# A mixture-of-experts router on VectorE: experts ranked by pairwise comparison, and the largest count taken behind the first selection

## The chip, the cores and the metric

The program runs on one core of one Trainium2 chip, as one launch. Its time is the device time of that core in microseconds (us), given as the median of several runs. The profile comes from one more execution, taken by the hardware profiler, with a time of its own. A core has TensorE (PE in the profile, its weight loads PEld) for matrix products into PSUM, VectorE (DVE) and ScalarE (ACT) for work on SBUF and PSUM, GpSimd (POOL), and queues that issue DMA, here mostly that of SyncE (SP). The engines run on their own and wait for one another by semaphores.

## The reference

One step of a two-layer decoder over 320 tokens: 256 of a prompt and 64 of a sample group (8 sequences of 8). Each layer is attention, a norm, a mixture of experts (MoE), a norm and a gated addition. The change is in the choice of experts, which is this part of the reference (16 experts in 4 groups of 4, the best 2 of the best group):

```python
aff = jax.nn.sigmoid((t @ router_w).astype(F32))
sel = aff + router_b.astype(F32)
grp_score = lax.top_k(sel.reshape(-1, N_GROUPS, E_PER_GROUP), TOP_K)[0].sum(-1)
g = jnp.argmax(grp_score, axis=-1)
in_group = (jnp.arange(N_EXPERTS) // E_PER_GROUP)[None, :] == g[:, None]
_, idx = lax.top_k(jnp.where(in_group, sel, -jnp.inf), TOP_K)
gate = jnp.take_along_axis(aff, idx, axis=-1)
gate = gate / jnp.sum(gate, axis=-1, keepdims=True)
...
for e in range(N_EXPERTS):
    hdn = jax.nn.silu(t @ w_gate[e]) * (t @ w_up[e])
    out = out + combine[:, e:e + 1] * (hdn @ w_down[e])
```

`top_k` and `argmax` take the earlier of two equal values.

## The kernel before

The kernel is written by hand, one instruction stream for each engine; nothing is ordered by a scheduler, so what is written first on an engine runs first. On VectorE most steps of the router go through `link(...)`: the instruction raises a semaphore at its end and the engine waits for it, so that the next instruction sees its result. Steps without `link` follow one another with no wait between them.

Tokens lie on the 128 partitions, in three tiles (128, 128 and 64 tokens) side by side. All router values sit in a small tensor `G`, 14 rows of 48 numbers per partition (3 tiles by 16 experts); `g3(m)` is row m.

What runs in each layer, in order, around the change:

- Norm and router product. VectorE normalises the third tile (L2086, L2087), TensorE turns it (L711) and multiplies by the router weights (L928), ScalarE takes the sigmoid into `G` row 0 (L1623, L1624).
- Choice of experts, on VectorE, from L2132 to L2171. The bias is added (L2132). The sum of the two largest of each group of four is taken by maxima and minima of pairs (L2136 to L2143). `first_of_max` (L2147 to L2151) marks the first largest of a set: a maximum, a comparison, a product with falling codes, a maximum, a comparison. It runs three times: over the 4 groups, over the 16 experts with other groups masked out (L2157 to L2160), and again with the first choice masked out (L2163). Then come the 0/1 mask of the chosen experts in row 8 (L2167), the gate values (L2168), and sums over the tiles in row 11 (L2170, L2171), which raise `mask_ready`.
- Positions. TensorE counts, by products with a triangular matrix and with ones (L964 to L966), which place each token takes in its expert's list and how many tokens each expert has. It raises `pos_mm`. Meanwhile VectorE norms the gates (L2174 to L2176).
- Behind `pos_mm`, on VectorE: the counts go to `COUNT` as integers with the largest of them (L2178 to L2180, raising `dispatch_ready`); the places go to `WHERE`, -1 for a token that is not in the expert's list (L2182, L2184); `select` compares places with `WHERE` and writes `SEL`, a 0/1 matrix for expert 0 (L2216, raising `sel_ready`). Then gates and addresses are worked out (L2186 to L2195).
- TensorE loads the largest count from `COUNT` into a register (L983), waits for `sel_ready` and gathers the rows of expert 0 as a product with `SEL` (`pick_rows`, L974, 12 matmuls). A branch on the count (L986) leads to the sparse path, which is the one taken here: no expert has more than 128 tokens. ScalarE and GpSimd read the same count for the same branch.
- The expert loop on TensorE. For each of 16 experts: 16 matmuls by the gate weights (L1030) and 16 by the up weights (L1033), the next expert's rows (L974), turns of 128 by 128 (L1040, L1013), 16 matmuls by the down weights (L1051). Each pass begins with a register load of its count and a branch (L1060, L1061). An expert with more than 64 tokens takes a longer way.
- The weights of an expert are 6 MB, in three of six slots of a ring in SBUF. SP's queue issues their transfers (L429 gate and up in halves, L440 down), each behind a wait for TensorE to have finished with what lies in the slot. The transfers of the first two experts are issued before the router ends, as their slots are free by then.

## Time and profile before

| | |
|---|---|
| runs, median (lowest to highest of 3) | 1352.49 us (1351.63 to 1354.49) |
| profiled execution, its own time | 1350.7 us |
| its span in the trace | 1349.0 us |
| busy PE, PEld, DVE, ACT, POOL | 1207.3, 605.6, 518.7, 342.7, 126.5 us |
| mean granted clock of TensorE | 0.96 of full speed |
| moved by DMA | 364.32 MB, mean 270 GB/s |

The span lies 1.7 us below the profiled execution's time. A busy TensorE is not TensorE at its peak. The share of busy time is an average over stages with different limits: attention with paged keys (to about 330 us), output projection and router (to about 389 us), the experts of layer 0 (to about 645 us), the same for layer 1 (router about 944 to 1008 us, experts to about 1265 us). The chain that ended last is read back from the last instruction; "issue" in it is time in which the engine waited for nothing that the profile shows. Two instructions with no wait between them overlap, so the start of the next tells more than the end of the first.

### The profile page before, as it was taken

What the parts mean: (1) busy time and instruction counts of PE and PEld (TensorE: products, weight loads), DVE (VectorE), ACT (ScalarE), POOL (GpSimd) and SP (SyncE); (2) the same over time, 40 slices, a digit from 0 to 9 for tenths busy, and PEclk for the clock granted to TensorE, in tenths of its full rate; (3) what the DMA queues carried; (4) which work ended last, traced back from release to release, by engine and by line L of the source; (5) the groups of instructions that cost most, each with busy time, mean ns of one, the idle gap of its engine ahead of it and who ended that gap; (6) DMA issues with size and microseconds to landing.
All of it is one profiled execution on the core that took longest, in us unless ns stands there. A gap on an engine that the chain in (4) does not pass through costs nothing.

```text
span 1349.0 us, 21649 instructions
## 1 busy us (share of the span) xinstructions
PE 1207.3 (89%) x7359; PEld 605.6 (45%) x7360; DVE 518.7 (38%) x1050; ACT 342.7 (25%) x747; POOL 126.5 (9%) x240
## 2 busy tenths in 40 slices
PE   7999999998959999999799996888969999999774
PEld 3445666665533333333345454555443333333232
DVE  2011656564641111111671887444371111111274
ACT  1112444444012112111124143554211112112111
POOL 1111112110000000000521350000100000000100
PEclk9999999999969999999799998999979999999978
DMA  9964799967439799999735113337446989999720
GB/s 344 419 222 170 264 383 353 380 235 311 189 119 411 278 415 423 424 425 419 246 112 189 41 44 90 118 116 273 183 187 263 374 322 423 425 425 424 265 75 24
DMA packets 95074, 364.32 MB, mean 270 GB/s; under 512 B 14832, under 2 KB 31248, under 8 KB 73248
## 3 DMA queue, kind: packets, MB, share of 16 engines
q1 hardware_dynamic: 75760, 294.18, 55.8%
q0 software_dynamic: 16560, 60.39, 12.4%
q10 hardware_dynamic: 2688, 8.91, 1.7%
q8 instruction: 36, 0.59, 0.2%
q14 instruction: 30, 0.25, 0.1%
HBM read 341.48 MB, written 21.97 MB: 269 GB/s over the span
## 4 chain that ended last, share of the span: by engine, by line
PE 64%; DVE 9%; SPq 5%; DMA 5%; issue 4%; ACT 3%; POOL 0%; DVEq 0%; ACTq 0%; POOLq 0%
PE PS L1030 15%; PE PS L1051 8%; PE PS L974 7%; PE PS L1245 6%; PE PS L943 5%; PE PS L1185 4%; PE PS L833 4%; DMA ring<-in_moe_w_up 3%; SPq L385 3%; PE PS L887 3%; SPq L485 2%; PE PS L846 2%; PE PS L1013 2%; PE PS L1040 1%; PE PS L1033 1%
## 5 line engine op out<-in xcount | busy, mean ns | idle before, releaser
L1030 PE MATMUL PS<-ring,QKV 128*64 128x512 f32 (+1 forms) x512 | 229.4, 597 | 5.9 <-ACT QKV L1495 3.8
L1033 PE MATMUL PS<-ring,QKV 128*64 128x512 f32 (+1 forms) x512 | 229.3, 596 | 0.0
L1495 ACT ACTIVATE QKV<-PS 128x512 f32<-128x512 f32 (+4 forms) x180 | 94.9, 527 | 358.3 <-PE PS L1051 106.1
L1030 PEld LDWEIGHTS PS<-ring,QKV 128*64 128x64 f32 (+1 forms) x512 | 71.4, 141 | 149.8 <-issue 148.2
L1051 PE MATMUL PS<-ring,QKV 128*64 128x512 f32 (+1 forms) x512 | 123.8, 598 | 0.2
L974 PE MATMUL PS<-X,QKV 128*64 128x512 f32 x432 | 103.8, 617 | 3.1 <-DVE QKV L2216 3.1
L2225 DVE TENSOR_TENSOR QKV<-QKV,PS 64x512 f32<-64x512 f32 (+1 forms) x32 | 21.7, 679 | 212.1 <-ACT QKV L1654 212.1
L2230 DVE COPY QKV<-PS 64x512 f32<-64x512 f32 (+1 forms) x32 | 22.2, 693 | 186.4 <-PE PS L1051 186.4
L744 PE MATMUL PS<-ring,XT 128*128 128x512 f32 (+1 forms) x320 | 87.7, 489 | 0.0
L1495 ACT ACTIVATE KP<-PS 128x512 f32<-128x512 f32 (+1 forms) x114 | 64.5, 579 | 80.2 <-PE PS L833 50.7
L1185 PE MATMUL PS<-ring,XT 128*64 128x256 f32 (+1 forms) x256 | 76.8, 532 | 6.5 <-ACT XT L1495 6.5
L1245 PE MATMUL PS<-ring,XT 128*64 128x256 f32 (+3 forms) x320 | 76.4, 440 | 1.5 <-DVE QB L2351 1.5
L1495 ACT ACTIVATE XT<-PS 128x512 f32<-128x512 f32 (+2 forms) x120 | 47.8, 452 | 112.2 <-PE PS L711 57.6
L1654 ACT ACTIVATE QKV<-PS 64x512 f32<-64x512 f32 (+1 forms) x32 | 18.9, 591 | 221.7 <-PE PS L1033 221.7
L1033 PEld LDWEIGHTS PS<-ring,QKV 128*64 128x64 f32 (+1 forms) x512 | 71.5, 141 | 7.8 <-issue 7.7
L943 PE MATMUL PS<-ring,XT 128*128 128x512 f32 (+1 forms) x256 | 70.1, 488 | 3.0 <-issue 3.0
L833 PE MATMUL PS<-C,ring 128*128 128x128 f32 x528 | 70.0, 279 | 2.2 <-DVE QB L1978 2.2
L1051 PEld LDWEIGHTS PS<-ring,QKV 128*64 128x64 f32 (+1 forms) x512 | 37.7, 140 | 63.8 <-issue 63.8
L678 POOL DMA_INDIRECT QKV<-places,IDX x12 | 12.9, 1074 | 537.3 <-DMA places<-QKV 534.2
L833 PEld LDWEIGHTS PS<-C,ring 128*128 128x128 f32 x528 | 58.9, 142 | 9.1 <-issue 8.1
L974 PEld LDWEIGHTS PS<-X,QKV 128*64 128x64 f32 x432 | 32.5, 142 | 66.0 <-issue 62.7
L744 PEld LDWEIGHTS PS<-ring,XT 128*128 128x128 f32 (+1 forms) x320 | 41.0, 163 | 46.6 <-issue 41.6
(325 smaller groups left out, 1507.2 us busy)
## 6 DMA issues: line engine op xcount, KB each, us to landing
ring<-in_moe_w_gate SPq DMA_DIRECT2D x64, 1024.0 KB, 11.6
ring<-in_moe_w_up SPq DMA_DIRECT2D x64, 1024.0 KB, 13.7
ring<-in_moe_w_down SPq DMA_DIRECT2D x32, 2048.0 KB, 12.8
...
```

The lines of the kernel that those rows point to most:

```text
L385: return sp.value_load(pt_sb[0:1, bass.ds(b * NPAGE + j, 1)], min_val=0, max_val=pool_pages - 1)
L744: ins = pe.matmul(PS[p0:p1, banks[u % 4], 0:c1 - c0], XT[:, k, t0:t0 + rows], wt[:, k, c0:c1], start=(k == 0), stop=(k == KD - 1))
L833: ins = pe.transpose(PS[:, (2 * j + half) % 4, k * 128:(k + 1) * 128], kpage[:, j, (4 * half + k) * 128:(4 * half + k + 1) * 128], ident)
L887: ins = pe.matmul(PS[32 * t:32 * t + 32, 6, 256:512], AT[0:keys, j, 32 * t:32 * t + 32], v, start=(j == 0), stop=(j == NPAGE))
L943: ins = pe.matmul(PS[p0:p1, 4 + u % 4, 0:c1 - c0], XT[:, k, t0:t0 + rows], w[:, k, c0:c1], start=(k == 0), stop=(k == KD - 1))
L974: ins = pe.matmul(PS[64 * half:64 * half + 64, bank, :], SEL[:, par, t, places:places + 64], X[:, t, 512 * half:512 * half + 512], start=( ...
L1030: ins = pe.matmul(PS[0:m, 0, :], XE[:, k, 0:m], wg[:, k, :], start=(k == 0), stop=(k == KD - 1))
L1033: ins = pe.matmul(PS[p1:p1 + m, 1, :], XE[:, k, 0:m], wu[:, k, :], start=(k == 0), stop=(k == KD - 1))
L1051: ins = pe.matmul(PS[p1 * half:p1 * half + m, 6 + half, :], MHT[:, 0, k, 0:m], wd[:, k, 512 * half:512 * half + 512], start=(k == 0), stop ...
L1185: ins = pe.matmul(PS[p0:p1, 6 - j, 0:c1 - c0], XT[:, k, t0:t0 + rows], wg[:, k, c0:c1], start=(k == 0), stop=(k == KD - 1))
L1245: ins = pe.matmul(PS[p0:p1, B_BANK[n], 0:c1 - c0], XT[:, k, t0:t0 + rows], wt[:, k, c0:c1], start=(k == 0), stop=(k == KD - 1))
L1495: ins = act.activation(dst, src, ACT.Copy) if scale is None else \
```

## The change

Three things are changed, in both layers, since the router is shared.

First, the choice of experts. Each group's score is the largest of the six sums of two of its values. Then `beaten` compares four values with one another in one pass: for each value, how many are larger (four places), and how many are equal and earlier (four more, by a product with a new constant `earlier`). A sum over these eight places is the value's rank. This is done for the 4 groups (`GROUP_BEATEN`) and for the 4 experts in each group (`BEATEN`), both in a part of `QKV` that is free at that time. Eight times the group's rank is added to the expert's rank, so that the chosen experts are those with rank 0 and 1, and the mask is a comparison with 2.

Second, the places count from 1 in place of 0 (the constant `place`), so a token that is not in the list has 0 in `WHERE` and the subtraction of 1 is left out.

Third, the order behind `pos_mm`: `WHERE` and `select` come first on VectorE, and the counts with the largest of them behind. On TensorE the first `pick_rows` comes ahead of the wait for `dispatch_ready` and the load of the count.

```diff
-    put("expcode", np.broadcast_to(NE - np.arange(NE), (P, NE)))
-    put("grpcode", np.broadcast_to(NG - np.arange(NG), (P, NG)))
+    put("earlier", np.broadcast_to(np.arange(4)[None] < np.arange(4)[:, None], (P, 4, 4)))
...
-    put("place", np.broadcast_to(np.arange(128), (P, 128)))
+    put("place", np.broadcast_to(np.arange(1, 129), (P, 128)))
...
+        BEATEN = QF[:, 1024:1408].rearrange("p (g e c) -> p g e c", g=12, e=4)
+        GROUP_BEATEN = QF[:, 1408:1504].rearrange("p (t g c) -> p t g c", t=3, g=4)
         XE = QF[:, 2048:3072].rearrange("p (k n) -> p k n", k=KD)
         YS = (QF[:, 6144:7168], QF[:, 8192:9216])
         YOUT = QF[:, 6144:9216].rearrange("p (t n) -> p t n", t=3)
@@ -979,10 +980,10 @@
                 return ins
 
             def experts(layer):
+                pe.wait_ge(*at(f"sel_ready{layer}", 1))
+                pick_rows(layer, 0, 0, 4).then_inc(S(f"rows_mm{layer}"), 1)
                 pe.wait_ge(*at(f"dispatch_ready{layer}", 1))
                 most = pe.value_load(COUNT[0:1, NE:NE + 1], min_val=0, max_val=TOK)
-                pe.wait_ge(*at(f"sel_ready{layer}", 1))
-                pick_rows(layer, 0, 0, 4).then_inc(S(f"rows_mm{layer}"), 1)
                 with pe.If(most < 129):
                     for name in ("first_picked", "gate_up_mm", "ht_mm", "y_mm"):
                         pe.sem_inc(S(f"{name}{layer}"), PER_LAYER[name + "#"])
@@ -2126,63 +2127,58 @@
                 ve.memset(G[:, 0, :], 1.0).then_inc(S(f"aff_ones{layer}"), 1)
                 ve.wait_ge(*at("stored", 96 if layer == 0 else 96 + 144))
                 link(ve.memset(MH[:, 0, :], 0.0))
-                link(ve.memset(WHERE[:, 3 * NE:], -1.0))
+                link(ve.memset(WHERE[:, 3 * NE:], 0.0))
                 ve.wait_ge(*at(f"aff{layer}", 1))
                 ve.wait_ge(*at("router_b_landed", 16))
                 link(ve.tensor_tensor(g3(1), g3(0), G[:, 13, 0:NE].unsqueeze(1).to_broadcast([P, 3, NE]), ALU.add))
                 s4 = G[:, 1, :].rearrange("p (g e) -> p g e", g=12)
-                hi = G[:, 2, 0:24].rearrange("p (g e) -> p g e", g=12)
-                lo = G[:, 2, 24:48].rearrange("p (g e) -> p g e", g=12)
-                ve.tensor_tensor(hi, s4[:, :, 0::2], s4[:, :, 1::2], ALU.max)
-                link(ve.tensor_tensor(lo, s4[:, :, 0::2], s4[:, :, 1::2], ALU.min))
-                top, second, third = G[:, 3, 0:12], G[:, 3, 12:24], G[:, 3, 24:36]
-                ve.tensor_tensor(top, hi[:, :, 0], hi[:, :, 1], ALU.max)
-                ve.tensor_tensor(second, hi[:, :, 0], hi[:, :, 1], ALU.min)
-                link(ve.tensor_tensor(third, lo[:, :, 0], lo[:, :, 1], ALU.max))
-                link(ve.tensor_tensor(second, second, third, ALU.max))
-                link(ve.tensor_tensor(top, top, second, ALU.add))
-
-                def first_of_max(values, code, mx, out, w):
-
-                    link(ve.tensor_reduce(mx, values, AX.X, ALU.max))
-                    link(ve.tensor_tensor(out, values, mx.unsqueeze(2).to_broadcast([P, 3, w]), ALU.is_equal))
-                    link(ve.tensor_tensor(out, out, code, ALU.mult))
-                    link(ve.tensor_reduce(mx, out, AX.X, ALU.max))
-                    link(ve.tensor_tensor(out, out, mx.unsqueeze(2).to_broadcast([P, 3, w]), ALU.is_equal))
-
+
+                def beaten(out, values, n):
+
+                    other = values.unsqueeze(2).to_broadcast([P, n, 4, 4])
+                    own = values.unsqueeze(3).to_broadcast([P, n, 4, 4])
+                    earlier = cst("earlier").rearrange("p (e c) -> p e c", e=4).unsqueeze(1).to_broadcast([P, n, 4, 4])
+                    ve.tensor_tensor(out[:, :, :, 0:4], other, own, ALU.is_gt)
+                    link(ve.tensor_tensor(out[:, :, :, 4:8], other, own, ALU.is_equal))
+                    link(ve.tensor_tensor(out[:, :, :, 4:8], out[:, :, :, 4:8], earlier, ALU.mult))
+
+                pairs = G[:, 2:4, :].rearrange("p m n -> p (m n)")[:, 0:72].rearrange("p (g c) -> p g c", g=12)
+                ve.tensor_tensor(pairs[:, :, 0:2], s4[:, :, 0::2], s4[:, :, 1::2], ALU.add)
+                ve.tensor_tensor(pairs[:, :, 2:4], s4[:, :, 0:2], s4[:, :, 2:4], ALU.add)
+                ve.tensor_tensor(pairs[:, :, 4:5], s4[:, :, 0:1], s4[:, :, 3:4], ALU.add)
+                link(ve.tensor_tensor(pairs[:, :, 5:6], s4[:, :, 1:2], s4[:, :, 2:3], ALU.add))
+                group_score = G[:, 4, 0:12].rearrange("p (t g) -> p t g", t=3)
+                link(ve.tensor_reduce(G[:, 4, 0:12], pairs, AX.X, ALU.max))
+                beaten(GROUP_BEATEN, group_score, 3)
+                beaten(BEATEN, s4, 12)
+                group_rank, rank = G[:, 4, 12:24], G[:, 5, :].rearrange("p (g e) -> p g e", g=12)
+                ve.tensor_reduce(group_rank.rearrange("p (t g) -> p t g", t=3), GROUP_BEATEN, AX.X, ALU.add)
+                link(ve.tensor_reduce(rank, BEATEN, AX.X, ALU.add))
+                link(ve.scalar_tensor_tensor(rank, group_rank.unsqueeze(2).to_broadcast([P, 12, EG]), 8.0, rank,
+                                             ALU.mult, ALU.add))
                 mx = G[:, 12, 0:3]
-                grp = G[:, 4, 0:12]
-                first_of_max(top.rearrange("p (t g) -> p t g", t=3), cst("grpcode").unsqueeze(1).to_broadcast([P, 3, NG]), mx,
-                             grp.rearrange("p (t g) -> p t g", t=3), NG)
-                link(ve.tensor_scalar(G[:, 4, 12:24], grp, -1.0, BIG, ALU.add, ALU.mult))
-                sel4 = G[:, 5, :].rearrange("p (g e) -> p g e", g=12)
-                link(ve.tensor_tensor(sel4, s4, grp.unsqueeze(2).to_broadcast([P, 12, EG]), ALU.mult))
-                link(ve.tensor_tensor(sel4, sel4, G[:, 4, 12:24].unsqueeze(2).to_broadcast([P, 12, EG]), ALU.add))
-                code = cst("expcode").unsqueeze(1).to_broadcast([P, 3, NE])
-                first_of_max(g3(5), code, mx, g3(6), NE)
-                link(ve.scalar_tensor_tensor(g3(5), g3(6), -3.0 * BIG, g3(5), ALU.mult, ALU.add))
-                first_of_max(g3(5), code, mx, g3(7), NE)
                 upto = G[:, 11, 0:48]
-                ve.tensor_tensor(upto[:, 0:NE], G[:, 6, 0:NE], G[:, 7, 0:NE], ALU.add)
-                link(ve.tensor_tensor(g3(8), g3(6), g3(7), ALU.add))
+                ve.tensor_scalar(upto[:, 0:NE], G[:, 5, 0:NE], 2.0, None, ALU.is_lt)
+                link(ve.tensor_scalar(g3(8), g3(5), 2.0, None, ALU.is_lt))
                 link(ve.tensor_tensor(g3(9), g3(8), g3(0), ALU.mult))
                 link(ve.memset(G[NS:P, 8, 32:48], 0.0))
                 link(ve.tensor_tensor(upto[:, NE:2 * NE], G[:, 8, 0:NE], G[:, 8, NE:2 * NE], ALU.add))
                 ve.tensor_tensor(upto[:, 2 * NE:48], upto[:, NE:2 * NE], G[:, 8, 2 * NE:48], ALU.add)\
                   .then_inc(S(f"mask_ready{layer}"), 1)
                 t0, t1 = g3(1), g3(2)
+                ve.tensor_scalar(g3(6), g3(5), 0.0, None, ALU.is_equal)
+                ve.tensor_scalar(g3(7), g3(5), 1.0, None, ALU.is_equal)
                 link(ve.tensor_reduce(mx, g3(9), AX.X, ALU.add))
                 link(ve.reciprocal(mx, mx))
                 link(ve.tensor_tensor(g3(10), g3(9), mx.unsqueeze(2).to_broadcast([P, 3, NE]), ALU.mult))
                 ve.wait_ge(*at(f"pos_mm{layer}", 1))
+                link(ve.scalar_tensor_tensor(WHERE[:, 0:3 * NE].rearrange("p (e t) -> p t e", t=3),
+                                             PS[:, 3, 0:48].rearrange("p (t e) -> p t e", t=3), 1.0, g3(8),
+                                             ALU.add, ALU.mult))
+                select(layer, 0, 0)
                 ve.tensor_copy(COUNT[0:1, 0:NE], PS[0:1, 3, 48:48 + NE])
                 link(ve.tensor_reduce(G[0:1, 12, 8:9], PS[0:1, 3, 48:48 + NE], AX.X, ALU.max))
                 ve.tensor_copy(COUNT[0:1, NE:NE + 1], G[0:1, 12, 8:9]).then_inc(S(f"dispatch_ready{layer}"), 1)
-
-                link(ve.scalar_tensor_tensor(t1, PS[:, 3, 0:48].rearrange("p (t e) -> p t e", t=3), 1.0, g3(8),
-                                             ALU.add, ALU.mult))
-                link(ve.tensor_scalar(WHERE[:, 0:3 * NE].rearrange("p (e t) -> p t e", t=3), t1, -1.0, None, ALU.add))
-                select(layer, 0, 0)
                 ve.tensor_tensor(t0, g3(6), g3(10), ALU.mult)
                 link(ve.tensor_tensor(t1, g3(7), g3(10), ALU.mult))
                 ve.tensor_reduce(GATES[:, 0, :], t0, AX.X, ALU.add)
```

The order of the instructions at three places shows what is moved. A name in it is the tensor that is written, then those that are read; the shape is partitions by elements; a bracket holds the semaphores that the instruction waits for.

VectorE before, the choice among 16 experts, from the mask of the groups to the masking of the first choice (`vector_chain` is the semaphore of `link`):

```order
L2157 TENSOR_SCALAR G<-G 128x12 [waits vector_chain]
L2159 TENSOR_TENSOR G<-G 128x48 [waits vector_chain]
L2160 TENSOR_TENSOR G<-G 128x48 [waits vector_chain]
L2147 TENSOR_REDUCE G<-G 128x3 [waits vector_chain]
L2148 TENSOR_TENSOR G<-G 128x48 [waits vector_chain]
L2149 TENSOR_TENSOR G<-G,C 128x48 [waits vector_chain]
L2150 TENSOR_REDUCE G<-G 128x3 [waits vector_chain]
L2151 TENSOR_TENSOR G<-G 128x48 [waits vector_chain]
L2163 SCALAR_TENSOR_TENSOR G<-G 128x48 [waits vector_chain]
```

Every one of these waits for the one before. VectorE now, from the group scores to the mask (`QKV` holds `BEATEN` and `GROUP_BEATEN`, `C` the constant `earlier`):

```order
L2151 TENSOR_REDUCE G<-G 128x12 [waits vector_chain]
L2141 TENSOR_TENSOR QKV<-G 128x12x4 [waits vector_chain]
L2142 TENSOR_TENSOR QKV<-G 128x12x4
L2143 TENSOR_TENSOR QKV<-QKV,C 128x12x4 [waits vector_chain]
L2141 TENSOR_TENSOR QKV<-G 128x48x4 [waits vector_chain]
L2142 TENSOR_TENSOR QKV<-G 128x48x4
L2143 TENSOR_TENSOR QKV<-QKV,C 128x48x4 [waits vector_chain]
L2155 TENSOR_REDUCE G<-QKV 128x12 [waits vector_chain]
L2156 TENSOR_REDUCE G<-QKV 128x48
L2157 SCALAR_TENSOR_TENSOR G<-G 128x48 [waits vector_chain]
L2161 TENSOR_SCALAR G<-G 128x16 [waits vector_chain]
L2162 TENSOR_SCALAR G<-G 128x48
```

The shapes are those of the results: the two sums L2155 and L2156 read 96 and 384 elements. Fewer instructions stand in a row, some of them without a wait, and three of them have 192 elements.

VectorE before, behind the product of the positions (`pos_mm`), up to the selection and what follows it:

```order
L2178 CAST COUNT<-PS 1x16 [waits pos_mm#,vector_chain]
L2179 TENSOR_REDUCE G<-PS 1x1
L2180 CAST COUNT<-G 1x1 [waits vector_chain]
L2182 SCALAR_TENSOR_TENSOR G<-PS,G 128x48
L2184 TENSOR_SCALAR QKV<-G 128x3x16 [waits vector_chain]
L2216 TENSOR_TENSOR QKV<-C,QKV 128x384 [waits vector_chain]
L2186 TENSOR_TENSOR G<-G 128x48
```

VectorE now, at the same place (L2212 is the selection):

```order
L2175 SCALAR_TENSOR_TENSOR QKV<-PS,G 128x3x16 [waits pos_mm#,vector_chain]
L2212 TENSOR_TENSOR QKV<-C,QKV 128x384 [waits vector_chain]
L2179 CAST COUNT<-PS 1x16
L2180 TENSOR_REDUCE G<-PS 1x1
L2181 CAST COUNT<-G 1x1 [waits vector_chain]
L2182 TENSOR_TENSOR G<-G 128x48
```

The three steps on the counts have moved behind the selection, and the step of 48 elements that subtracted 1 is gone.

TensorE before, from the last product of the positions to the turn of the first rows (`TENSOR_LOAD` is the load of the largest count, `ISA` belongs to it):

```order
L966 MATMUL PS<-G,C 128x16
L983 TENSOR_LOAD COUNT [waits dispatch_ready#,pt_evac#]
L983 ISA x2
L974 MATMUL PS<-X,QKV 64x512 [waits sel_ready#]
L974 MATMUL PS<-X,QKV 64x512 x5
L986 COMPARE_AND_BRANCH
L1013 MATMUL PS<-C,QKV 128x128 [waits rows_evac#]
```

TensorE now:

```order
L967 MATMUL PS<-G,C 128x16
L975 MATMUL PS<-X,QKV 64x512 [waits sel_ready#,pt_evac#]
L975 MATMUL PS<-X,QKV 64x512 x5
L986 TENSOR_LOAD COUNT [waits dispatch_ready#]
L986 ISA x2
L987 COMPARE_AND_BRANCH
L1014 MATMUL PS<-C,QKV 128x128 [waits rows_evac#]
```

The load of the count has moved from ahead of the first `pick_rows` to behind it; the branch stood behind it already.

## Rows read from the trace of the kernel before

**Rows 1.** The page: the chain that ended last, its shares by engine.
```profile
PE 64%; DVE 9%; SPq 5%; DMA 5%; issue 4%; ACT 3%; POOL 0%; DVEq 0%; ACTq 0%; POOLq 0%
```

**Rows 2.** The chain of layer 0, 366 to 480 us: start, us, what.
```profile
379.00 0.22 DVE G L2132
...
385.60 0.19 DVE G L2171
...
385.83 0.66 PE PS L964 x2
...
387.40 0.16 DVE COUNT L2178
...
388.22 0.57 DVE QKV L2216
...
388.84 5.41 PE PS L974 x12
...
403.69 2.58 PE PS L974 x12
...
407.61 3.59 PE PS L1051 x16
411.20 0.42 PE PS L1030
```

**Rows 3.** The same chain in layer 1, 1003 to 1030 us.
```profile
1004.83 0.18 DVE G L2171
...
1008.06 4.93 PE PS L974 x12
...
1024.14 2.58 PE PS L974 x12
```

**Rows 4.** Timeline, 370 to 392 us: start, us, engine, line, operation, out<-in.
```profile
379.24 0.18 DVE L2136 TENSOR_TENSOR G<-G 128x24 f32<-128x24 f32 x1
379.34 0.18 DVE L2137 TENSOR_TENSOR G<-G 128x24 f32<-128x24 f32 x1
...
382.27 0.21 DVE L2148 TENSOR_TENSOR G<-G 128x48 f32<-128x48 f32 x1
382.51 0.21 DVE L2149 TENSOR_TENSOR G<-G,C 128x48 f32<-128x48 f32 x1
...
388.69 0.20 DVE L2186 TENSOR_TENSOR G<-G 128x48 f32<-128x48 f32 x1
388.81 0.20 DVE L2187 TENSOR_TENSOR G<-G 128x48 f32<-128x48 f32 x1
```

**Rows 5.** VectorE's groups by shape: count, busy us, mean ns, idle before.
```profile
L2216 DVE TENSOR_TENSOR QKV<-C,QKV 128x384 f32<-128x384 f32 x34 | 19.0, 559 | 26.0 <-issue 25.9
...
L2040 DVE TENSOR_REDUCE small<-QB 128x8 f32<-128x1024 f32 x2 | 2.4, 1220 | 0.5 <-ACT QB L1599 0.5
...
L2109 DVE TENSOR_TENSOR X<-X,SM 128x512 f32<-128x512 f32 x4 | 4.3, 1064 | 0.1
...
L2147 DVE TENSOR_REDUCE G<-G 128x3 f32<-128x48 f32 x4 | 0.8, 203 | 0.1
```

**Rows 6.** SP's queue, 340 to 680 us: start, us, the transfer it issued.
```profile
367.11 0.33 SPq L440 DMA_DIRECT2D ring<-in_moe_w_down  x1
401.26 0.34 SPq L429 DMA_DIRECT2D ring<-in_moe_w_gate  x1
```

**Rows 7.** Busy time by stretch; last three: granted clock, DMA share, GB/s.
```profile
376.00:401.00 25.00, 15.53 (x69) 7.80 (x69) 10.03 (x54) 4.07 (x8) 0.97 (x2) 0.63 0.15 53
...
470.00:640.00 170.00, 168.65 (x797) 61.78 (x796) 31.46 (x48) 32.09 (x58) 0.00 (x0) 1.00 1.00 416
```

**Rows 8.** What TensorE waited for, 388 to 660 us: total us, times, longest.
```profile
PE PS L1030 <- DMA ring<-in_moe_w_up: 1.2, 2, 0.8
```

**Rows 9.** The same view, 640 to 700 us.
```profile
PE PS L1134 <- issue: 3.8, 1, 3.8
```

**Rows 10.** Timeline, 390 to 412 us; the bracket: idle before, and its end.
```profile
393.54 0.56 DVE L2216 TENSOR_TENSOR QKV<-C,QKV 128x384 f32<-128x384 f32 x1 [2.57 <-issue]
```

2 lines of the change are left out of this document (1 added, 1 removed).

## The prediction

> **What bounds the kernel now.** I read the chain that ended last first. TensorE holds 64% of it and VectorE 9% [rows 1], so VectorE's work counts only where it stands alone in the chain. The router is such a place: in layer 0 every step of the choice of experts is a link of the chain, from L2132 at 379.00 to L2171 at 385.60 us; then come TensorE's three products of positions (L964, 385.83), VectorE again from L2178 (387.40) through the selection (L2216, 388.22), and the first gather of rows (L974, 388.84) [rows 2]. In layer 1 the same: from L2171 to L974 it takes 1008.06 - 1004.83 = 3.23 us, against 388.84 - 385.60 = 3.24 us in layer 0 [rows 2, 3]. So from the first step of the choice to the first gather 9.84 us pass in each layer, with nothing else in the chain.
>
> The second question is whether the expert loop behind the router starts earlier if the router ends earlier. The weights of two experts are ordered before; SP's queue issues nothing between 367.11 and 401.26 us, and then the gate weights of the third expert, when TensorE has used the first half of the first expert's [rows 6]. Over 376 to 401 us the DMA engines are busy for 0.15 of the time, while over 470 to 640 us they are busy all of it at 416 GB/s (in these rows the last three numbers are granted clock, DMA share and GB/s, the second is TensorE's busy time) [rows 7]. In that later stretch TensorE is busy for 168.65 of 170 us, and in the whole loop it waits 1.2 us for weights [rows 7, 8]. So the loop is fed by a stream that TensorE itself starts: gather, first expert, freed slot, transfers. If the gather comes earlier by some time, all of it does.
>
> **Part 1, the ranking.** First the price of a step on VectorE. Linked steps of 48 elements start 0.24 us apart (L2148, L2149), for 0.21 us of work; steps without a wait start 0.10 us apart at 24 elements (L2136, L2137) and 0.12 us at 48 (L2186, L2187) [rows 4]. Size costs 1.04 ns an element: 384 elements take 559 ns against 0.21 us for 48, and a sum or maximum over 1024 takes 1220 ns against 203 ns over 48 [rows 4, 5]. So a linked step costs 0.24 us at 48 elements, 0.20 at 12 or 16, 0.39 at 192, and a reduction of 72 0.26 and of 384 0.58; a step without a wait 0.09 at 12 or 16, 0.27 at 192, 0.17 at 96.
>
> The chain before takes 6.60 us from the start of L2132 to that of L2171. The new one to the same point: the bias 0.24; four sums of pairs, three without a wait and one linked, 0.10 + 0.10 + 0.09 + 0.20 = 0.49; the maximum over 72 elements 0.26; the comparison of the groups 0.12 + 0.24 + 0.24 = 0.60; that of the experts 0.27 + 0.39 + 0.39 = 1.05; the two sums 0.17 + 0.58 = 0.75; the addition of the ranks 0.24; the two masks 0.09 + 0.24 = 0.33; the gate values, a small memset and the first sum over tiles as before, 0.24 + 0.15 + 0.20 = 0.59 (the memset taken between the two prices of a small step). Sum 4.55, so **2.05 us less**. The largest single doubt is whether the new access patterns (values repeated along an inner dimension, results in blocks of four) run at one element per step: the nearest slow row is the gated addition L2109, which reads with a stride and takes 1064 ns for 512 elements, some 2 ns an element [rows 5]. At that price the 192-element steps cost 0.6 us more, the reductions 0.5 and the group steps 0.1, and 0.85 us are left. I take 1.04 ns, since the selection L2216, which also repeats a value along its inner dimension, pays that.
>
> One rule speaks against the sum. The row shows a step without a wait starting 0.10 us behind the one before it, not 0.2 [rows 4]. The Trainium skill (VectorE: DVE Perf Modes, The DRAIN you can't avoid) says that leaving out the semaphore between operations gains nothing, since each waits for the pipeline to empty anyway. By that rule the seven steps without a wait would cost their whole work, 0.21 us where I count 0.12, and the gain would be 7 x 0.09 = 0.6 us less in each layer, 4.1 us in all in place of 5.3; these rows do not bear it out for such small operations.
>
> **Part 2, behind the positions.** From L2178 to L2216 the three count steps, the addition and the subtraction take 388.22 - 387.40 = 0.82 us [rows 2]. Now one addition with a product of 48 elements stands there: 0.24 us. So **0.58 us less**. The comparisons for rank 0 and 1 are written ahead of the wait for the positions and cost nothing: with the sum, reciprocal and product that stood there they take about 1.0 us from L2171 on, and the positions come at 387.40, which is 1.80 us behind it [rows 2]. If that cover were gone, they would cost 0.24.
>
> **Part 3, TensorE's order.** The gather no longer waits for the load of the count, but that load was hidden: the gather starts 0.05 us after the selection ends at 388.79 (388.22 + 0.57) [rows 2]. So nothing is gained. The load and the branch now stand behind 5.41 us of matmuls [rows 2]. The count is written 0.4 us after the selection, and a load with branch costs VectorE less than half of 2.57 us, in which it does two of each and starts a loop [rows 10]. In the loop the same pair stands behind the 16 matmuls of L1051, and the next expert's first matmul starts at 411.20, the moment they end (407.61 + 3.59) [rows 2]: there it is hidden behind 3.59 us. I take nothing. ScalarE and GpSimd need the count only after the gather; VectorE's second selection, at 393.54 [rows 10], is wanted by the second gather at 403.69 [rows 2].
>
> **Sum.** 2.05 + 0.58 = 2.63 us in each layer, **5.3 us** in the two. Against the profiled execution's 1350.7 us that is 1345.4; the median of the runs stands 1.8 us higher, so I forecast **1347.2 us**.
>
> **Rivals.**
>
> *The clock shifts the gain about.* From 376 to 401 us the mean granted clock is 0.63 [rows 7], between the two levels of 1.2 and 2.4 GHz: TensorE idles in the router, the clock falls, and it rises somewhere in the gather or the first expert. From the first gather to the second it takes 403.69 - 388.84 = 14.85 us in layer 0 and 1024.14 - 1008.06 = 16.08 us in layer 1, for the same work [rows 2, 3]. That is 1.23 us of luck in each layer, and the shift can move each to either side. With both like layer 0 the gain is 6.5 us (1346.0), with both like layer 1 4.1 us (1348.4). This widens the forecast and has no sign.
>
> *The new steps cost more than their count says*: 2 ns an element, or no overlap of steps without a wait (0.09 us for each of seven). With the first alone a layer gains 0.85 + 0.58 = 1.43, in all 2.9 us: 1349.6. With both, 1.43 - 0.6 = 0.8 in a layer, 1.7 us in all: 1350.8. For it: no row has blocks of four. Against: all small rows here lie on one line.
>
> *The weight stream sets the end.* If transfers, and not TensorE, paced the loop, an earlier start would end in a longer wait for the last weights: 1352.5, no change. For it: the DMA engines are full from 470 to 640 us [rows 7]. Against: the stream stands still for 34 us before and is started by TensorE [rows 6], so it starts earlier too.
>
> *Slower: TensorE stalls at the load behind the gather.* If its queue does not run on past the load and branch until the gather is done, and the code behind the branch comes late, the turn of the first rows waits. The longest such gap is 3.8 us, behind the end of the loop, where TensorE waits for nothing shown [rows 9]. At that price in each layer, less 0.6 us for ScalarE's copy beside it, 3.2 us are lost against 2.63 gained: 1352.5 + 1.1 = 1353.6. It decides from 2.63 us of exposed stall on. Against: the branch stood behind the gather before, and only the load is new there.
>
> **How the numbers follow.** The forecast with its play of the clock (1346.0 to 1348.4) has 0.75; the dearer steps 0.15, half of that within 0.2% of the time before; the stream 0.05; the stall 0.05, of which 0.03 ends slower by more than 0.2%. A difference of 0.2% (2.7 us) is about what a measurement of this kernel can tell from no change; it lies at 1349.8. So faster by more than that 0.84, within it 0.13, slower 0.03. Range: the clock's ends widened by 1.4 us, the half width of the runs before, 1344.6 to 1349.8; the rest of the dear steps, the stream and the stall are left out.
>
> **What would show it.** On VectorE, L2133 (the bias) to the last sum of tiles at about 4.6 us, with steps of 192 elements of 0.36 us and the sum over 384 of about 0.56. From the positions' end to the gather about 0.95 us in place of 1.5. The first gather 9.84 - 2.63 = 7.2 us behind the bias step. No gap on TensorE between the gather's end and the turn beyond ScalarE's copy. SP's queue restarting earlier by the same 2.6 us, give or take the clock. Wrong would be: steps of 192 elements at 0.5 us; a new idle time of TensorE at the turn; or the expert loops growing by what the router lost.

## The result, and the profile after

| | before | after |
|---|---|---|
| median (lowest to highest of 6 runs) | 1352.49 (1351.08 to 1355.55) | 1343.24 (1341.54 to 1344.92) |
| ratio, 95% interval | | 0.9928 (0.9914 to 0.9942) |
| profiled execution, its span | 1350.7, 1349.0 | 1343.07, 1341.4 |

The changed kernel is 9.25 us faster; 5.3 had been forecast, and the time lies 1.4 us below the range. The same program was set against the kernel before three more times, on three chips, with 5.6, 7.1 and 5.9 us less. So two things need a cause: the gain that is always there, and what makes it 9.25 here.

The page after, the chain's shares by engine, against [rows 1]:

```profile
PE 66%; DVE 12%; ACT 5%; DMA 4%; issue 3%; DVEq 0%; POOL 0%; ACTq 0%; SPq 0%; POOLq 0%
```

The shares don't show the gain: VectorE's even rose from 9 to 12%, as the two chains do not run through the same work (the queue SPq holds 5% of the one and 0% of the other). The timeline of the router does (after, layer 0: start, us, engine, line, operation, out<-in; the bracket is the idle time before):

```profile
377.72 0.21 DVE L2133 TENSOR_TENSOR G<-G 128x48 f32<-128x48 f32 x1 [3.07 <-issue]
...
378.07 0.18 DVE L2147 TENSOR_TENSOR G<-G 128x24 f32<-128x24 f32 x1
378.16 0.17 DVE L2148 TENSOR_TENSOR G<-G 128x12 f32<-128x12 f32 x1
...
379.33 0.36 DVE L2141 TENSOR_TENSOR QKV<-G 128x192 f32<-128x192 f32 x1
379.60 0.35 DVE L2142 TENSOR_TENSOR QKV<-G 128x192 f32<-128x192 f32 x1
379.99 0.36 DVE L2143 TENSOR_TENSOR QKV<-QKV,C 128x192 f32<-128x192 f32 x1
380.38 0.25 DVE L2155 TENSOR_REDUCE G<-QKV 128x12 f32<-128x96 f32 x1
380.55 0.54 DVE L2156 TENSOR_REDUCE G<-QKV 128x48 f32<-128x384 f32 x1
...
382.26 0.17 DVE L2166 TENSOR_TENSOR G<-G 128x16 f32<-128x16 f32 x1
...
384.05 0.22 DVE L2175 SCALAR_TENSOR_TENSOR QKV<-PS,G 128x48 f32<-128x48 f32 x1 [0.87 <-PE PS L967]
384.31 0.56 DVE L2212 TENSOR_TENSOR QKV<-C,QKV 128x384 f32<-128x384 f32 x1
...
385.01 4.27 PE L975 MATMUL PS<-X,QKV 128*64 128x512 f32 x12 [1.07 <-DVE QKV L2212]
...
389.98 0.66 PE L1014 MATMUL PS<-C,QKV 128*128 128x128 f32 x4 [0.69 <-ACT QKV L1496]
...
396.41 0.34 SPq L430 DMA_DIRECT2D ring<-in_moe_w_gate  x1
```

From the bias to the last sum over tiles: 382.26 - 377.72 = 4.54 us, where it was 6.60 [rows 2]. From the bias to the gather: 385.01 - 377.72 = 7.29 us, against 9.84 [rows 2]. SP's queue restarts 11.40 us behind the gather (396.41 - 385.01), against 401.26 - 388.84 = 12.42 us [rows 2, 6]. The chain of layer 1 says the same of the router (start, us, what):

```profile
995.42 0.22 DVE G L2133
...
1001.75 0.23 DVE QKV L2175
1002.00 0.57 DVE QKV L2212
1002.71 4.35 PE PS L975 x12
...
1016.51 2.58 PE PS L975 x12
```

Here too 7.29 us from bias to gather, and then 13.80 us to the second gather, against 16.08 [rows 3]. That second difference is TensorE's clock. Busy time by stretch, before (us, then busy time and instructions of PE, PEld, DVE, ACT, POOL; then granted clock, DMA share, GB/s):

```profile
388.80:394.40 5.60, 5.39 (x12) 1.28 (x12) 2.45 (x12) 0.13 (x1) 0.00 (x0) 0.50 0.15 47
394.80:403.60 8.80, 7.65 (x38) 3.35 (x40) 0.00 (x0) 0.66 (x2) 0.00 (x0) 1.00 0.16 38
1008.00:1012.00 4.00, 3.94 (x10) 1.24 (x12) 1.93 (x12) 0.00 (x0) 0.00 (x0) 0.50 0.00 0
1012.60:1015.60 3.00, 1.26 (x8) 0.65 (x8) 0.56 (x1) 1.19 (x2) 0.00 (x0) 1.00 0.01 3
1016.00:1019.00 3.00, 3.00 (x10) 1.04 (x8) 0.00 (x0) 0.00 (x0) 0.00 (x0) 0.50 0.00 0
1019.40:1024.00 4.60, 4.60 (x25) 1.78 (x22) 0.00 (x0) 0.00 (x0) 0.00 (x0) 1.00 0.31 59
```

and after:

```profile
385.00:388.00 3.00, 2.99 (x8) 1.12 (x10) 2.08 (x13) 0.00 (x0) 0.54 (x1) 0.50 0.26 90
388.40:398.80 10.40, 8.59 (x44) 3.39 (x41) 0.56 (x1) 1.19 (x2) 0.00 (x0) 1.00 0.14 29
1002.70:1005.70 3.00, 2.99 (x8) 1.11 (x10) 2.07 (x13) 0.00 (x0) 0.00 (x0) 0.50 0.00 0
1006.20:1016.50 10.30, 8.58 (x42) 3.40 (x40) 0.56 (x1) 1.20 (x2) 0.00 (x0) 1.00 0.13 31
```

The gather begins at half clock (1.2 GHz) in both kernels, behind a router in which TensorE was busy for 2.57 of 9.80 us before and 2.59 of 7.30 us after (layer 0, bias to gather). Before, the clock rises to full (2.4 GHz) 5.6 to 6.0 us behind the gather's start in layer 0, when the gather is over. In layer 1 it rises earlier, but then TensorE mostly waits for ScalarE's copies (busy for 1.26 of 3.00 us), and the clock falls once more and stays down from about 1016 to 1019 us, through work: a long stretch, 16.08 us. In the trace of after it rises 3.0 to 3.5 us into the gather in both layers and stays up: the shortest of these stretches.

The two spans differ by 7.6 us. By stages: 5.11 from the two routers, 1.02 + 2.28 = 3.30 from the two stretches behind the gather, 1.26 from the untouched stage ahead of the first output projection, and -1.71 from the stretch between the output projection and the bias in layer 1 (51.3 in place of 49.6 us; again the clock: from 944.5 to 947.7 us, early in that projection, the granted clock is 0.50 in the trace of after; in that of before it is 1.00 over the like stretch, 948.6 to 952.0 us); the rest, -0.36, is the long stretch between. From 7.6 to 9.25 us: the profiled execution of before lay 1.8 us below its own median (1352.49 - 1350.7), that of after 0.2 (1343.24 - 1343.07).

### The profile page after: what moved, and what is told of

Its sections match the earlier page's. It is cut to its first block, busy times and chain, and to the rows that moved or that the text cites. A ratio compares the mean times of both kernels' runs of the same rounds, so it can differ in the third digit from the quotient of the medians.

```text
span 1341.4 us, 21627 instructions
## 1 busy us (share of the span) xinstructions
PE 1206.2 (90%) x7359; PEld 608.3 (45%) x7360; DVE 515.3 (38%) x1028; ACT 343.4 (26%) x747; POOL 126.6 (9%) x240
## 4 chain that ended last, share of the span: by engine, by line
PE 66%; DVE 12%; ACT 5%; DMA 4%; issue 3%; DVEq 0%; POOL 0%; ACTq 0%; SPq 0%; POOLq 0%
PE PS L1031 15%; PE PS L1052 8%; PE PS L975 7%; PE PS L944 5%; PE PS L1246 5%; PE PS L1186 4%; PE PS L834 4%; DMA ring<-in_moe_w_up 3%; PE PS L888 3%; PE PS L847 2%; ACT XT L1540 2%; PE PS L1014 2%; PE PS L1456 1%; PE PS L1041 1%; PE PS L1034 1%
## 6 DMA issues: line engine op xcount, KB each, us to landing
ring<-in_moe_w_up SPq DMA_DIRECT2D x64, 1024.0 KB, 13.8
ring<-in_ple_gate_w SPq DMA_DIRECT2D x4, 2048.0 KB, 16.5
```

## The experiments

All figures by stages are in this table, each row from one trace: the start to the output projection of layer 0; from there to the bias; bias to gather; gather to second gather; from that to the output projection of layer 1; then the same three for layer 1; to the end. us. The starts are those of the chain, which has the second gather 0.1 to 0.2 us behind its first matmul.

| kernel | start | to bias | to gather | to 2nd gather | to layer 1 | to bias | to gather | to 2nd gather | to end | span |
|---|---|---|---|---|---|---|---|---|---|---|
| before | 329.4 | 49.6 | 9.84 | 14.85 | 544.9 | 49.6 | 9.85 | 16.08 | 324.9 | 1349.0 |
| after | 328.1 | 49.6 | 7.29 | 13.83 | 545.3 | 51.3 | 7.29 | 13.80 | 324.9 | 1341.4 |
| e1_rank_only | 327.9 | 49.6 | 7.76 | 16.35 | 544.7 | 51.3 | 7.76 | 14.87 | 324.5 | 1344.8 |
| e2_order_only | 329.2 | 49.6 | 9.36 | 13.73 | 545.7 | 51.3 | 9.35 | 16.05 | 324.9 | 1349.1 |
| e3_after_late | 328.5 | 49.6 | 9.95 | 15.78 | 544.3 | 51.3 | 9.96 | 15.72 | 324.6 | 1349.8 |
| e4_after_again | 330.8 | 49.6 | 7.28 | 13.72 | 545.1 | 51.3 | 7.29 | 13.94 | 325.0 | 1344.0 |
| e5_warm_before | 330.1 | 50.5 | 13.56 | 12.96 | 543.2 | 50.5 | 13.57 | 12.96 | 324.2 | 1351.5 |
| e6_warm_after | 327.0 | 50.5 | 9.27 | 12.96 | 545.5 | 52.2 | 9.27 | 12.96 | 324.4 | 1344.0 |
| e7_late_06 | 328.8 | 49.6 | 7.90 | 16.08 | 544.9 | 49.6 | 7.90 | 15.75 | 324.7 | 1345.2 |
| e8_late_12 | 329.9 | 49.6 | 8.51 | 16.51 | 545.4 | 49.6 | 8.52 | 13.76 | 325.9 | 1347.6 |
| e9_warm2_before | 328.7 | 48.6 | 9.22 | 12.26 | 545.6 | 50.3 | 9.21 | 12.27 | 325.6 | 1341.8 |
| e10_warm2_after | 331.3 | 48.6 | 6.67 | 12.26 | 545.6 | 50.3 | 6.67 | 12.42 | 325.2 | 1339.0 |
| e11_warm2_short | 327.8 | 49.6 | 7.07 | 12.26 | 546.0 | 51.3 | 6.68 | 13.96 | 325.0 | 1339.7 |
| e12_after_third | 327.1 | 49.6 | 7.29 | 14.94 | 544.0 | 49.6 | 7.28 | 15.91 | 326.7 | 1342.4 |
| e13_before_second | 329.7 | 49.6 | 9.83 | 14.85 | 543.9 | 51.3 | 9.83 | 15.88 | 324.7 | 1349.6 |
| e14_before_third | 327.6 | 49.6 | 9.84 | 14.86 | 544.4 | 49.6 | 9.83 | 16.51 | 325.2 | 1347.4 |
| e15_before_fourth | 329.2 | 49.6 | 9.83 | 15.98 | 545.0 | 49.6 | 9.83 | 16.37 | 325.3 | 1350.7 |
| e16_after_fourth | 329.5 | 49.6 | 7.30 | 16.53 | 547.2 | 51.3 | 7.29 | 15.91 | 326.7 | 1351.3 |
| e17_warm2_before_again | 330.8 | 48.6 | 9.21 | 12.27 | 546.3 | 50.3 | 9.23 | 12.27 | 325.3 | 1344.2 |
| e18_warm2_after_again | 330.6 | 48.6 | 6.68 | 12.26 | 545.1 | 50.3 | 6.68 | 12.26 | 324.6 | 1337.1 |

"Less" and "more" below are against the kernel before, measured beside it on the same chip; the ratio has its 95% interval.

### The parts, and the router's gain taken back

e1_rank_only is the changed kernel with the places from 0, the counts ahead of `WHERE` and the load ahead of the gather, as before (the edit in short, not as code):

```diff
-    link(WHERE = (PS + 1) * mask); select(layer, 0, 0); counts
+    counts; link(t1 = (PS + 1) * mask); link(WHERE = t1 - 1); select(layer, 0, 0)
-    pick_rows(...); wait dispatch_ready; most = pe.value_load(...)
+    wait dispatch_ready; most = pe.value_load(...); wait sel_ready; pick_rows(...)
```

> The change with its ranking alone: places from 0 and the old order behind the positions. In the trace of the change the way from the bias step to the first gather is 7.29 us, 2.55 less than before (9.84); with the ranking alone it should be 9.84 - 2.0 = 7.8 us. From the first gather to the second it took 14.85 and 16.08 us before and 13.8 in both layers with the change. Theory 'router only': 2 x 2.0 = 4.0 us are gained, 1348.5, and the rest of what the change gained is spread of the runs. Theory 'clock': the gain is the router's and beside it up to 2.3 us in each layer, by where the gather falls against the rise of the granted clock: 1344 to 1349, and the gather to gather times of the trace say which. Theory 'closer order': the clock rises earlier because the gather follows the positions more closely; not so here, so 15 to 16 us from gather to gather and 1348.5.

1346.02 us, 4.9 less, 0.9964 (0.9952 to 0.9977). Bias to gather 7.76 us: the ranking alone takes off 9.84 - 7.76 = 2.08 us in each layer.

e2_order_only is the kernel before with the same edit the other way round (VectorE's part in short; the places and TensorE's order change with it):

```diff
-    counts; link(t1 = (PS + 1) * mask); link(WHERE = t1 - 1); select(layer, 0, 0)
+    link(WHERE = (PS + 1) * mask); select(layer, 0, 0); counts
```

> The kernel before with the new order alone: places from 1, selection ahead of the counts, gather ahead of the load of the count. The way from bias to gather should be 9.84 - 0.55 = 9.3 us. Theory 'router only': 1.1 us gained, 1351.4. Theory 'closer order': the gather follows the positions after 1.0 in place of 1.5 us, so 13.8 us from gather to gather in both layers and some 1348. Theory 'clock': 0.55 us earlier against the clock's steps, which can give between 13.8 and 16.1 us from gather to gather; no gain beyond 1.1 us unless the trace shows it there.

1351.10 us, no difference, 1.0002 (0.9990 to 1.0014). Bias to gather 9.36 us: 0.48 less in each layer. Its 1.0 us in all is below what this measurement can tell; one of its stretches behind the gather took 13.73 us with the long router, so the short time there does not need the short router. Timeline of e2_order_only:

```profile
387.15 0.22 DVE L2178 SCALAR_TENSOR_TENSOR QKV<-PS,G 128x48 f32<-128x48 f32 x1 [1.06 <-PE PS L966]
387.41 0.56 DVE L2215 TENSOR_TENSOR QKV<-C,QKV 128x384 f32<-128x384 f32 x1
...
388.12 1.94 PE L974 MATMUL PS<-X,QKV 128*64 128x512 f32 x3 [1.07 <-DVE QKV L2215]
```

The step and the selection cost 0.26 us from start to start where I had counted 0.24, and the gather starts 0.15 us behind the selection's end (387.41 + 0.56 = 387.97), where it was 0.05 [rows 2]. This belongs to TensorE's order: by the chains it is 0.14 us in e2, e3, e4 and after, where the load of the count stands behind the gather, and 0.04 to 0.05 us in before and e1, where it stands ahead. Why is not shown.

e3_after_late, e7_late_06 and e8_late_12 are the changed kernel with 13, 3 and 6 useless linked steps behind the bias:

```diff
+    for _ in range(13):
+        link(ve.tensor_tensor(G[:, 12, 24:36], G[:, 1, 0:12], G[:, 1, 12:24], ALU.add))
```

> The change with 13 linked steps of 12 elements behind the bias that compute nothing that is used, 13 x 0.20 = 2.6 us: the gather comes when it came before, all else is the change. Bias to gather 9.9 us. Theory 'router only': 1352.5, as before. Theory 'closer order': it keeps the 13.8 us from gather to gather, 1343.2 + 5.2 = 1348.4. Theory 'clock': what counts is when the gather comes, so 14.9 to 16.1 us again and 1352 to 1353.

1351.54 us, no difference, 1.0004 (0.9992 to 1.0017). The 13 steps take 2.62 us (timeline of e3_after_late):

```profile
378.13 0.21 DVE L2133 TENSOR_TENSOR G<-G 128x48 f32<-128x48 f32 x1 [3.07 <-issue]
378.37 2.62 DVE L2135 TENSOR_TENSOR G<-G 128x12 f32<-128x12 f32 x13
381.03 0.18 DVE L2148 TENSOR_TENSOR G<-G 128x24 f32<-128x24 f32 x1
```

With the router's length put back and everything else of the change kept, the whole gain is gone. So none above 1.1 us, the lower end of this interval, lies outside the length of the router, in TensorE's order for one. The theory 'closer order' falls as well: e2 and e3 have the new order, and three of their four stretches behind the gather took 15.72 to 16.05 us.

> The change with 3 idle linked steps behind the bias, 0.6 us in each layer. Theory 'router only': 2 x 0.6 = 1.2 us slower than the change (1345.4 on the chip of the last runs), 1346.6. Theory 'clock': the gather starts 0.6 us later and misses the rise of the clock that it had; gather to gather goes from 13.8 to between 14.9 and 16.4 us, so that 0.6 us of delay cost 1.7 us or more in a layer: 1348 to 1351.

1346.87 us, 4.2 less, 0.9965 (0.9954 to 0.9976).

> The same with 6 idle steps, 1.2 us in each layer. Theory 'router only': 2.4 us slower than the change, 1347.8. Theory 'clock': gather to gather at 14.9 to 16.4 us again, so 1349 to 1352, and little or no slower than with 0.6 us of delay if it comes out at the lower end of that.

1349.09 us, 2.0 less, 0.9991 (0.9978 to 1.0004).

e4_after_again is the changed kernel, no edit, on the chip of e1 to e3:

> The change once more, for a second trace beside the others: 1343 us, bias to gather 7.3 us. Theory 'router only': the gather to gather times are a matter of luck, anything from 13.8 to 16.1 us, and the median may come out at 1347. Theories 'clock' and 'closer order': 13.8 us in both layers once more.

1345.36 us, 5.6 less, 0.9958 (0.9946 to 0.9970). The six put side by side, the routers' shortening by the traces (both layers) and what the time did:

| | e3 | e2 | e8 | e7 | e1 | e4 |
|---|---|---|---|---|---|---|
| routers shorter by | -0.2 | 1.0 | 2.7 | 3.9 | 4.2 | 5.1 |
| time less by | -0.6 | -0.1 | 2.0 | 4.2 | 4.9 | 5.6 |

What the router saves arrives at the end about one for one, within 1.1 us. The three smaller savings lie 0.4 to 1.1 us below that line and the three larger ones 0.3 to 0.7 us above it. The intervals reach 1.5 to 1.8 us to either side, so no step up at one length is shown, and one of 1 to 2 us is not ruled out.

The stretches behind the gather and the medians did not go together. In e4 the stretches were 13.72 and 13.94 us, as 'clock' expected, but the median came out at 1345.36 and not at 1343. In e7 they were 16.08 and 15.75 us, again as 'clock' expected, and the median was that of 'router only' (1346.87, expected 1346.6). In e8 one was long (16.51 us) and one short (13.76).

### Is the short stretch behind the gather the change's?

Three explanations of the 3.30 us there were left: the shorter router makes the clock rise at a better point, always; or it does so more often; or the point varies from one execution to the next, whatever the router's length. The same two programs again, without an edit:

> The change a third time, on the chip of the three others: it was 9.2 us faster than before in the first comparison and 5.6 us on another chip. From the steps (5.1 us in the router, and 13.8 in place of 15.5 us from gather to gather, 3.3 in all) it should be about 8 us faster, 1343; theory 'router only' 5 us, 1346.

1345.37 us, 0.9950 (0.9935 to 0.9964), 7.1 less. Its stretches took 14.94 and 15.91 us, not 13.8. "Always" falls.

> The kernel before, for a second trace of it. The way from bias to gather must be 9.84 us in both layers. Gather to gather: if the clock favours the change on the average, 14.9 to 16.4 us here (14.85 and 16.08 in the first trace; 13.7 to 15.9 in three of the change); if the place against the clock is luck for both, 13.7 to 13.9 us must turn up here as often.

> The kernel before once more: 9.84 us from bias to gather; gather to gather 14.9 to 16.4 us if the clock favours the change, else 13.7 to 16.4 us as it falls.

> The same, a fourth trace: with the first three, eight ways from gather to gather. A mean of 15.4 us or more against 14.4 of the change's six says that some 2 us of its gain are the clock's; a mean near 14.4 says that the router's 5.1 us are all there is on the average.

> The change, for a fourth trace beside them, on the same chip: 7.28 us from bias to gather, 13.7 to 16 us from gather to gather. The median 5 us below before by the router alone, 7 us if the clock gives 1 us in each layer.

The three of before: 1351.59, 1353.27 and 1352.07 us, where the same program beside them on the same chip took 1351.07 (ratios 1.0002, 1.0017 and 1.0010, the second with an interval of 1.0007 to 1.0027). So two sets of runs of one program can differ by 2.2 us, outside the interval: it does not hold all of the noise. After took 1345.19 us, 5.9 less, 0.9959 (0.9946 to 0.9971). Its profiled execution was the longest of its seven (1352.93), and shows the same second fall (e16_after_fourth, layer 0, by stretch, columns as above):

```profile
386.40:391.40 5.00, 5.00 (x12) 1.31 (x12) 2.14 (x13) 0.00 (x0) 0.54 (x1) 0.50 0.19 56
391.80:394.80 3.00, 1.34 (x8) 0.82 (x10) 0.07 (x1) 1.08 (x2) 0.00 (x0) 1.00 0.01 3
395.20:398.20 3.00, 3.00 (x10) 1.15 (x8) 0.00 (x0) 0.00 (x0) 0.00 (x0) 0.50 0.00 0
398.60:402.80 4.20, 4.20 (x23) 1.65 (x20) 0.00 (x0) 0.00 (x0) 0.00 (x0) 1.00 0.35 72
```

In all sixteen stretches of these eight traces (four of each kernel) the time goes with the point at which the clock rises: 3.0 to 3.4 us behind the gather's start gives 13.7 to 13.9 us; 3.9 to 5.1 us a second fall and 15.9 to 16.5; 5.4 to 5.9 us gives 14.9. The ten stretches of e1, e2, e3, e7 and e8 fit the same order, with a second fall from 3.6 us on. After has mean 14.82 us over its eight, before 15.67. That is 0.85 us less in each layer, but the eight of after spread from 13.72 to 16.53. The first six of after had a mean of 14.4 us, and against that before's 15.67 met the mark set ahead of e15 (15.4 or more) for a gain of the clock; the last two of after (16.53 and 15.91) took most of it back. The early rise stands in four of after's eight and in none of before's, but also once in e2, with the long router, and once in e8. So 'more often' is what the traces lean to, and it is not shown.

### The clock held up

If the clock is the cause of that spread, useless matmuls around the router should remove it. They read constants and write a part of PSUM that is free (the function as it stands, its uses in short):

```diff
+            def warm(bank, count):
+
+                a = CONST["before"][0]
+                for _ in range(count):
+                    pe.matmul(PS[:, bank, :], cst("ones"), C[:, a:a + 512], start=True, stop=True)
...
+    (around the turns and the router product)      warm(3, 4); warm(3, 4); warm(3, 1)
+    (ahead of the wait for mask_ready)             warm(7, 12)     # after: 7
+    (behind the positions, the gather, the turn)   warm(7, 2); warm(7, 1); warm(7, 2)
```

> The kernel before with matmuls of no use (128 x 512, into PSUM that is free there) where TensorE waits in the router: 9 around the router product, 12 ahead of the positions, 2 behind them, 1 behind the first gather and 2 behind its turn. They should keep the granted clock at full speed from the router product to the first expert. If the part of the gain beyond the router's own steps is the clock, the way from the first gather to the second falls to about 12 us here in both layers (14.9 and 16.1 before), and the kernel gets faster by 2 x 3.5 us, and by up to 1.5 for positions at the full clock: 1342 to 1345. If it is not the clock, 15 us remain and 1351 with them.

> The change with the same useless matmuls (7 in place of 12 ahead of the positions, as the wait there is 1.8 us shorter). Theory 'clock': with the clock held up gather to gather takes the same 12 us as in the kernel before with such matmuls, so that the two differ by the router's own 2 x 2.55 = 5.1 us only, and this is the fastest of all: 1337 to 1340. Theory 'closer order', or another cause on the engines: the gather to gather times still differ, and the two kernels differ by 7 us or more.

1355.23 (1.0028, 1.0016 to 1.0040) and 1347.09 us (0.9969, 0.9956 to 0.9981). The clock stayed up, and the stretch behind the gather was 12.96 us in both kernels and both layers. But I had counted too many of them (e5_warm_before, timeline):

```profile
381.20 10.58 PE L920 MATMUL PS<-C 128*128 128x512 f32 x24
391.61 0.32 PE L974 MATMUL PS<-G,C 128*128 128x48 f32 x2
```

Twelve take 10.58 us, as each stands as two records: 0.88 us each at full clock, twice what I had assumed. They held up the positions, and the router became 13.56 and 9.27 us long. The pair differs by 8.1 us, its routers by 2 x 4.29 = 8.6.

With fewer (3, 2 and one of 256 columns around the product; 6 ahead of the positions, 4 in after; one behind; 256 columns behind the gather, twice that behind the turn):

> The kernel before with fewer useless matmuls: in the last pair 128 x 512 took 0.87 us and not the 0.43 that I had counted, so the 12 ahead of the positions held them up by 4.4 us. Now 3 and 2 around the router product, 6 ahead of the positions, 1 behind them, half-width ones behind the gather (1) and its turn (2). They should end before VectorE's mask: bias to gather about 9.84 - 0.75 = 9.1 us, as the positions run at the full clock. If the clock is what stretches gather to gather, that falls to 12.0 us in both layers (12.96 in the last pair, with too many useless matmuls), and the kernel to about 1351 - 2 x (3.5 + 0.7) = 1343. If not, 1350.

> The change with the same, 4 in place of 6 ahead of the positions. Bias to gather 7.28 - 0.75 = 6.5 us, gather to gather 12.0 us as in the kernel before with them. Theory 'clock': the two differ by the router's own 2 x 2.55 = 5.1 us, and this is the fastest version, 1338. Theory 'closer order': they differ by 7 us or more.

1340.41 (0.9921, 0.9896 to 0.9945) and 1338.17 us (0.9901, 0.9880 to 0.9922). The second is the fastest of all kernels here. Its layer 0 and layer 1 by stretch (e10_warm2_after):

```profile
386.00:399.00 13.00, 12.67 (x57) 5.26 (x58) 3.15 (x16) 1.37 (x3) 0.54 (x1) 1.00 0.21 49
1005.00:1017.00 12.00, 11.68 (x56) 5.16 (x55) 1.93 (x3) 1.78 (x3) 0.00 (x0) 1.00 0.38 137
```

Full clock throughout, and the second gather 12.26 to 12.42 us behind the first in both kernels. But the medians differ by 2.2 us only, where the routers differ by 2 x 2.55 = 5.1. So the pair ran once more:

> The kernel before with useless matmuls around its router, as in the third pair, measured once more beside its partner on one chip. The theory that the router's gain reaches the end one for one: with TensorE's clock held up, both gathers lie about 12.3 us apart in both kernels, and this one is 2 x (9.22 - 6.67) = 5.1 us slower than its partner. The rival, that a part of the gain is given back later once the clock no longer differs: 2 to 3 us slower, as the medians of the first pair had it (2.2 us).

> The changed kernel with the same useless matmuls. One for one: 5.1 us less than its partner, and some 12 us less than the kernel before without them. The rival: 2 to 3 us less than its partner; then the trace must show where, as a stage behind the second gather that is longer by 1 to 1.5 us in each layer than in the partner.

1341.57 (0.9927, 0.9908 to 0.9946) and 1338.96 us (0.9912, 0.9894 to 0.9930): 2.6 us again. The two traces, though, differ by 7.1 us (1344.2 and 1337.1): 5.08 in the routers, 1.1 in the long stretch to layer 1, 0.9 in the rest, and no stage behind the second gather is longer by 1 us or more in the changed kernel, as the rival had it. But the profiled execution of e17 was the longest of its six (1345.89 us). Over both pairs the twelve runs of the one have the mean 1341.6 us and the twelve of the other 1338.8: 2.8 less, where the routers make 5.1. What differs is the rest of the runs. Of the twelve of the warmed kernel before, four had a mean granted clock of 0.974 to 0.977 and took 1338.4 to 1339.3 us; the other eight (0.970 to 0.972) took 1343.0 on the mean, against 1338.6 for the eleven of the changed one in that band: 4.4 us. So at like clock most of the 5.1 is there. Where those four kept the clock up is open, as none of them was profiled, and with it why half of the routers' difference is missing from the medians of both pairs.

With none around the router product, two of 512 columns ahead of the positions, and one, one and two of 256 behind:

> The change with useless matmuls behind the router product only: 2 ahead of the positions (3.5 us at the low clock), half-width ones behind the positions, the gather and its turn. The clock has fallen by then, and the question is whether this raises it before the gather ends: if so, gather to gather 12 to 13.5 us and 1340 to 1343; if not, 13.8 to 16 us, and 1344 to 1348.

1340.67 us, 0.9919 (0.9898 to 0.9940). Layer 0 kept its clock behind the gather (12.26 us), layer 1 did not (13.96): by stretch, e11_warm2_short,

```profile
383.40:394.00 10.60, 9.83 (x46) 4.23 (x48) 3.55 (x17) 1.20 (x2) 0.54 (x1) 1.00 0.10 26
998.00:1000.60 2.60, 1.58 (x9) 0.97 (x8) 2.10 (x13) 0.00 (x0) 0.00 (x0) 1.00 0.00 0
1001.20:1004.00 2.80, 2.80 (x8) 0.89 (x6) 1.67 (x9) 0.00 (x0) 0.00 (x0) 0.50 0.00 0
```

the same useless work, and a fall in the gather of one layer alone.

### All runs together

Over all chips, the 141 runs of the unedited kernel before have the mean 1351.64 us and the 31 of after 1345.08: 6.6 less. The routers make 5.1 of it. The rest, 1.5, is of the size of the 2 x 0.85 us behind the gathers, and as little shown. It goes in part with the mean granted clock: at 0.959 or 0.960 before took 1350.2 us (40 runs) and after 1345.1 (21 runs), 5.1 less. That is a reading and no proof, since a shorter router, spent at half clock, raises the mean by itself, by an estimated 0.002 (half of 5.1 us in 1345). The clock also orders the runs of one kernel: before took 1352.5 us on the mean at a mean granted clock of 0.955 or 0.956 (54 runs) and 1350.2 at 0.959 or 0.960 (40 runs).

## Why the prediction was wrong

**What bounds the kernel: right.** The router's length stands in the chain, and what it loses or gains arrives at the end (the six kernels above). It did not in full in the two pairs with the smaller number of useless matmuls, where 2.2 and 2.6 of 5.1 us arrived in the medians.

**Part 1: right.** 2.05 us forecast, 2.06 and 2.08 measured; bias to last sum 4.55 forecast, 4.54 measured. The steps of 192 elements start 0.27 and 0.39 us apart, the sum over 384 takes 0.54 us: about the price per element that was counted, also with four-element blocks. The steps without a wait overlap: those at 378.07 and 378.16 start 0.09 us apart and take 0.18 and 0.17. Without that overlap the chain would have been 5.15 us by the prediction's count, and it was 4.54. The Trainium skill (VectorE: DVE Perf Modes, The DRAIN you can't avoid) says that the wait for the pipeline cannot be skipped by leaving out semaphores; the trace does not agree with that for these steps. The same section of the Trainium skill also says that a next operation that is not held starts earlier, and with that the trace agrees.

**Part 2: right, but for 0.02 us.** 0.58 forecast; the step ahead of the selection costs 0.26 us in place of 0.24. Together with part 3 0.47 to 0.50 were measured.

**Part 3: put at nothing, it cost 0.09 us a layer.** With the load behind it the gather starts 0.14 us behind the selection in place of 0.05. The load and the branch themselves stay hidden: TensorE waits 0.69 us ahead of the turn, for ScalarE's copy [the row of L1014 above], and as long as in the kernel before (at 394.92). The rival of a stall at the load falls, and so does that of dearer steps.

**The weight stream: right.** SP's queue restarts with the gather; TensorE's wait for weights over layer 0's loop stays, 1.3 us in place of 1.2 [rows 8] (after, what TensorE waited for, 386 to 660 us: total us, times, longest):

```profile
PE PS L1031 <- DMA ring<-in_moe_w_up: 1.3, 2, 0.8
```

**The clock: the step that failed.** "That is 1.23 us of luck in each layer, and the shift can move each to either side. With both like layer 0 the gain is 6.5 us (1346.0)". I took the two stretches that the trace of before happened to show, 14.85 and 16.08 us, for the two ends. The runs show 13.72 to 16.53 us for the unedited kernels. Both stretches at 13.8, as in the profiled execution, give 2 x 2.55 + 3.30 = 8.4 us, not 6.5; with that the range, widened by the same 1.4 us, would have begun at 1342.7 and held the result. That the clock falls a second time in layer 1 could be seen in the trace of before; that an earlier rise would keep it up could not, but nothing bounded the term at layer 0's value either.

**The range: too narrow for a second reason.** It added 1.4 us for the median of runs, and counted only the clock behind the gather. The forecast also carried over that before's median stood 1.8 us above its profiled execution; after's stood 0.2 above. The untouched stages move as well: 327.0 to 331.3 us to the first output projection, 49.6 or 51.3 us from the output projection to the bias of layer 1 (51.3 in one of before's four traces and three of after's). Medians of the unedited kernel before lay from 1350.63 to 1353.27 us, both on one chip. Put together, 1347.2 forecast and 1343.24 measured differ by 4.0 us: 3.3 less behind the gathers, 1.6 less from profiled execution to median, 0.8 more in the untouched stages, 0.15 more in the routers.

The other three comparisons of the same program gave 5.6, 7.1 and 5.9 us less: the forecast of 5.3 was near the lasting gain. What made the first 9.25 is open in part. The short stretches are 3.30 us of it in the one execution that was profiled, and they are the clock's; but e4 had stretches as short in its profiled execution, and its median was 5.6 less. So the size of the first result is luck that the traces explain only in part.
